# Feed-forward input products grouped by width within a 128-row chunk, and one normalisation moved ahead of another step

### What is the reference?

```
def layer_norm(x, g, b):
    xf = x.astype(jnp.float32)
    mu = jnp.mean(xf, -1, keepdims=True)
    var = jnp.mean(jnp.square(xf - mu), -1, keepdims=True)
    return (xf - mu) * lax.rsqrt(var + LN_EPS) * g + b

x = layer_norm(DEEPNORM_ALPHA * x + xa, ln_x_g[l], ln_x_b[l])      # "x2" in the kernel
ff = conv_ffn(x, ffn_in[l], ffn_conv_w[l], ffn_conv_b[l], ffn_out[l])
...
x = layer_norm_2(DEEPNORM_ALPHA_2 * x + y, ln_g[l, 1], ln_b[l, 1])  # "x5" in the kernel
y = swiglu_ffn(x, w1[l], w3[l], w2[l])

def swiglu_ffn(x, w1, w3, w2):
    return (jax.nn.silu(x @ w1) * (x @ w3)) @ w2
```

### What was edited?

Three edits are made.

1. The kind "D" is gone from `products`, and a function `double` takes its place for all of its calls. Per chunk `k` it issues first the four wide products with `whi` (s = 0 to 3), then the four narrow ones with `wlo`. The number of products, their operands and their places in `ps` are the same.
2. In `second_tile` the normalisation of tile 1's pieces 0 and 1 stands ahead of `tile_low` 3, no longer behind it.
3. The early `lo_to(153)` is gone; `lo_to(unit)` stands behind `tile_low` 4. For "x5" it has nothing left to do.

```diff
-D_BLOCK = [("D", s * P, P, 0, s * UNIT) for s in range(CB)]
...
-                            if kind == "D":
-                                o = ps[:, bank + at:bank + at + 2 * T]
-                                pe.matmul(o, whi[:, slot, k, c:c + P], hi[:, kc, :, :], start=first, stop=False,
-                                          skip_group_check=True)
-                                ins = pe.matmul(o[:, 0:T], wlo[:, slot, k, c:c + P], hi[:, kc, 0, :], start=False, stop=stop,
-                                                skip_group_check=True)
-                                continue
...
+            def double(bank, units, hi, first_of=None, turning=None):
+
+                for u in range(units):
...
+                    pe.wait_ge(lo_done, w.at("unit"))
+                    slot = (w.n["unit"] - 1) % SLOTS
+                    for k in range(CB):
+                        for s in range(CB):
+                            mm(ps[:, bank + s * UNIT:bank + s * UNIT + 2 * T], whi[:, slot, k, s * P:s * P + P],
+                               hi[:, CB * u + k, :, :], u + k == 0, False)
+                        for s in range(CB):
+                            x = mm(ps[:, bank + s * UNIT:bank + s * UNIT + T], wlo[:, slot, k, s * P:s * P + P],
+                                   hi[:, CB * u + k, 0, :], False, u + 1 == units and k + 1 == CB)
+                    x.then_inc(unit_done, 1)
...
                     else:
-                        products(D_BLOCK, 4, act_hl, None, 0)
+                        double(0, 4, act_hl)
                     pe.wait_ge(silu_used, w.at("used"))
-                    products(D_BLOCK, 4, act_hl, None, 2048)
+                    double(2048, 4, act_hl)
...
                 tile_deviation(1)
                 tile_low(name, act_h, act_l, 2)
+                tile_normal(name, 1, (0, 1))
                 tile_low(name, act_h, act_l, 3)
-                tile_normal(name, 1, (0, 1))
                 tile_low(name, act_h, act_l, 4)
+                lo_to(unit)
                 lo_to(unit + 1)
...
-                if c == 0:
-                    lo_to(153)
```

More of the change, by code:

```diff
@@ L971, in products @@
                     ins.then_inc(unit_done, 1)
+            def double(bank, units, hi, first_of=None, turning=None):
+                for u in range(units):
+                    if turning:
+                        for q in turning[1][u]:
+                            flip(turning[0], q)
+                    if first_of:
+                        pe.wait_ge(piece_ready, pieces(first_of, u + 1))
+                    pe.wait_ge(lo_done, w.at("unit"))
[8 more added lines that the diff above has]
+                    x.then_inc(unit_done, 1)
             def column(parts=F_BLOCK, units=4, hi=act_h, lo=act_l, first_of=None, chunk=0, last=True, turning=None):
```

### What does the profiler show before the change?

One profiled execution on the slowest core, in us unless ns is written; L12 is line 12 of the kernel. 1 busy time (PEld: TensorE's weight loads), 2 busy tenths in 40 slices (PEclk: granted clock), 3 DMA queues, 4 the chain that ended last, 5 costly groups with the idle time before them and its releaser, 6 DMA issues.

```text
span 3345.2 us, 43422 instructions
## 1 busy us (share of the span) xinstructions
PE 3280.6 (98%) x18557; PEld 2852.9 (85%) x18557; DVE 1998.9 (60%) x1622; ACT 1351.4 (40%) x898; POOL 0.2 (0%) x4
## 2 busy tenths in 40 slices
PE   8999999999989999999999999999999999999998
PEld 8988888887878888888888889799998888888886
DVE  6455666657677666675565675774455544444555
ACT  4333555433335444443333443343333444444332
POOL 0000000000000000000000000000000000000000
PEclk9999999999999999999999999999999999999999
DMA  7644556678436555555646455665445555555653
GB/s 260 215 156 159 175 191 230 210 251 293 161 114 205 195 176 178 199 188 194 220 161 206 160 168 186 208 209 168 164 158 194 193 185 188 187 177 190 197 190 138
DMA packets 309425, 635.60 MB, mean 190 GB/s; under 512 B 10889, under 2 KB 16821, under 8 KB 307125
## 3 DMA queue, kind: packets, MB, share of 16 engines
q1 hardware_dynamic: 296080, 587.50, 52.3%
q10 hardware_dynamic: 13220, 46.25, 3.8%
HBM read 618.51 MB, written 15.20 MB: 189 GB/s over the span
## 4 chain that ended last, share of the span: by engine, by line
PE 90%; DVE 5%; ACT 2%; issue 2%; DMA 1%; ACTq 0%; SPq 0%; DVEq 0%
PE ps L969 41%; PE ps L954 19%; PE ps L964 14%; PE ps L956 10%; PE ps L1015 6%; ACT whi L571 1%; PE ps L1019 1%; DMA wraw<-in_w_in 1%; DVE wlo L1476 1%; DVE l_a L2138 1%; DVE m_t L1529 0%; DVE tok L1686 0%; DVE tok L1691 0%; DVE alt_l L1529 0%; DVE tok L1529 0%
## 5 line engine op out<-in xcount | busy, mean ns | idle before, releaser
L1476 DVE TENSOR_TENSOR wlo<-wraw,whi 128x2048 fp32r<-128x2048 f32 x549 | 1244.8, 2279 | 759.6 <-ACT whi L571 750.6
L571 ACT ACTIVATE whi<-wraw 128x2048 fp32r<-128x2048 f32 x549 | 1042.1, 1906 | 1433.0 <-PE ps L969 640.1
L954 PE MATMUL ps<-act_hl,whi 128*128 128x512 f32 x2688 | 949.9, 399 | 0.0
L956 PE MATMUL ps<-act_hl,wlo 128*128 128x256 f32 x2688 | 754.9, 281 | 0.0
L969 PE MATMUL ps<-whi,act_hl 128*128 128x512 f32 x2128 | 661.9, 392 | 1.6 <-DVE wlo L1476 1.6
L954 PEld LDWEIGHTS ps<-act_hl,whi 128*128 128x128 f32 x2688 | 505.1, 188 | 126.0
L956 PEld LDWEIGHTS ps<-act_hl,wlo 128*128 128x128 f32 x2688 | 507.8, 189 | 0.0
L969 PEld LDWEIGHTS ps<-whi,act_hl 128*128 128x128 f32 x2128 | 396.4, 188 | 84.1 <-issue 1.9
L964 PE MATMUL ps<-act_hl,whi 128*128 128x256 f32 (+1 forms) x2400 | 440.1, 286 | 4.5 <-DVE wlo L1529 3.7
L969 PE MATMUL ps<-wlo,act_hl 128*128 128x512 f32 x1064 | 414.4, 389 | 0.0
L964 PEld LDWEIGHTS ps<-act_hl,whi 128*128 128x128 f32 (+1 forms) x2400 | 375.9, 192 | 7.1 <-issue 5.0
(11 more groups left out here) (326 smaller groups left out, 2606.2 us busy)
## 6 DMA issues: line engine op xcount, KB each, us to landing
wraw<-in_w_in SPq DMA_DIRECT2D x156, 1024.0 KB, 5.2
wraw<-in_w SPq DMA_DIRECT2D x132, 1024.0 KB, 5.2
wraw<-in_ffn_in SPq DMA_DIRECT2D x88, 1024.0 KB, 5.1
wraw<-in_ffn_out SPq DMA_DIRECT2D x44, 1024.0 KB, 5.1
wraw<-in_w_branch SPq DMA_DIRECT2D x16, 1024.0 KB, 5.2
wraw<-in_w_mix_out SPq DMA_DIRECT2D x16, 1024.0 KB, 5.8
wraw<-in_w_out SPq DMA_DIRECT2D x16, 1024.0 KB, 5.3
wraw<-in_xk SPq DMA_DIRECT2D x16, 1024.0 KB, 5.3
```

Of the source, the lines that this page charges most:

```text
L571: act.activation(whi[:, slot, k, c], wraw[:, slot, k, c], ACT.Copy).then_inc(hi_done, 1)
L954: pe.matmul(o, whi[:, slot, k, c:c + P], hi[:, kc, :, :], start=first, stop=False, skip_group_check=True)
L956: ins = pe.matmul(o[:, 0:T], wlo[:, slot, k, c:c + P], hi[:, kc, 0, :], start=False, stop=stop, skip_group_check=True)
L1476: dve.tensor_tensor(wlo[:, slot, k, c], wraw[:, slot, k, c], whi[:, slot, k, c].bitcast(F32), ALU.subtract).then_inc(lo_done, 1)
```

### How long did it take before?

| | us |
|---|---|
| median of 3 runs | 3348.28 |
| lowest, highest | 3347.46, 3348.9 |
| the profiled execution, its own time | 3347.13 |
| span of its trace, first to last instruction | 3345.2 |
| TensorE matmul busy | 3280.6 (98%) |
| TensorE weight load busy | 2852.9 (85%) |
| VectorE busy | 1998.9 (60%) |
| ScalarE busy | 1351.4 (40%) |
| mean granted TensorE clock | 0.993 |

### Faster or slower?

New time over old: 0.9956, so close to no change.

The changed kernel takes 3332.81 us (median of 5 runs, 3331.80 to 3333.38). The kernel before has 3347.46 us over the 5 runs now at hand. The ratio is 0.9956, with a 95% interval of 0.9942 to 0.9971: 14.7 us less (10 to 19 by the interval), where 12.6 were forecast. The forecast of 3335.7 us is 2.9 us too high, and the time lies inside the range.

What follows compares the result with a forecast made beforehand. TensorE, multiplying in 98% of the span, was taken as the bound. Grouping 6.9, first network's wait 2.1 and second's 3.6 summed to 12.6 us off the median 3348.28: 3335.7 us, range 3328.1 to 3339.9 (8 in 10: 3328 to 3343).

Steps and rivals of the forecast that it cites:

- What bounds the kernel: In the input products TensorE is busy in all of 45.20 us a round, so only its products' spacing counts.
- The grouping: Input products of `double`: a group of four pairs costs 1403 ns against 1413.3, saving 6.9 us over 672 groups.
- The sign given for the first narrow product: In the changed profile, the first narrow product of each group in `double` should take about 114 ns.
- The debt in full: Low end for `double`: the whole 27.7 ns fall due once a group and 7 come back; 4.2 us saved.
- the 6.7 ns: High end for `double`: changing width there and back costs a group what it costs a pair now; 13.5 us saved.
- Steps in `ps`: Input products: stepping to other 512 columns costs nothing; a rival had it cost 18.0 us, 3360.6 in all, slower outcomes 0.06.
- Any order of widths the same: Rival on input products: the mix costs the same in whatever order, only 5.7 us saved, 3342.6 us; chance 0.15.
- The normalisation: Ahead of piece 4's transposes: starting it before `tile_low` 3 cuts TensorE's waits from 4.18 to 2.09 and 2.62 to 0.53 us.
- the rival of a wait that is merely moved: In `gate_apart`, unit 3's products wait for `tile_low` 3 as long as the transposes did; 3341.4 us, chance 0.04.
- The clock, second network: Behind the 0.53 us wait of "x5" the clock stays at 1.00, gaining 1.5 us more, 3.6 us in all.
- The clock, first network: Behind the 2.09 us wait of "x2" the clock falls again, so 2.1 us gained; at most about 3.1.
- `lo` of unit 153: VectorE, "x2": removal from the early place brings nothing; its 2.29 us behind `tile_low` 4 cost nothing, some 0.4 wait at full clock.

Runs made afterwards that it cites:

- sixteen: Changed kernel with all sixteen wide products of a unit ahead of its sixteen narrow ones: median 3326.94 us, ratio 0.9941 to the kernel before.
- turning units: Changed kernel with sixteen wide then sixteen narrow products in one unit, narrow first in the next, so width changes once a unit: input stretch 466.79 us.

### Why was the prediction right, and where it missed?

**What bounds the kernel.** Right: TensorE is busy in all of every input stretch, and only the order of its products changed the length; the order on VectorE did not (474.88 us with edits 2 and 3 alone).

**The grouping.** The forecast was 1403 ns a group and 6.9 us; measured are 1403.3 ns and 6.7 us. Building the group from two changes of width that the trace already held was sound at this size: the pieces were put at 930 and 473 ns and measure 929.2 and 474.2. The sign given for the first narrow product, about 114 ns, missed: it takes 117.5, and the other three give back the rest. The debt in full, which made the low end, and the 6.7 ns, which made the high end, are each what another size pays for one there and back: 20 ns from groups of eight on, 6.7 for pairs. The groups of two show that the pieces can't be used for every size.

**Steps in `ps`.** Priced at nothing; right, by two runs.

**Any order of widths the same.** This rival had 0.15 and fell: seven orders with the same products and weight loads gave seven lengths from 466.79 to 474.88 us. The rule of the Trainium skill on load time ("TensorE: Matmul & The Clock Gate", "LDWEIGHTS (loading the stationary operand)") may hold for a load by itself, but what I concluded from it for the order of products was wrong by these lengths.

**The normalisation.** The waits were forecast at 2.09 and 0.53 and are 2.11 and 0.54 us. Unit 3 had no wait for `tile_low` 3, so the rival of a wait that is merely moved is out.

**The clock, second network.** Forecast 3.6 us, measured 3.57.

**The clock, first network.** This is the term that missed. I let the clock fall again behind the remaining wait and took 2.1 us; it stayed, and the stretch gave 3.20. The value I took is the other of two that occur: with the clock down, the same order gives 29.08 us, which is 2.0 below the kernel before. So the term fits four of the ten profiled executions, and the high end of 3.1 the others. The step that missed is reading the fall of the clock from the length of the wait alone, with 1.58 and 2.23 us on either side: at the same 2.1 us both occur, and what parts them is when the wait came.

**`lo` of unit 153.** Taking it from the residual sums gave nothing, as forecast. In its new place it was forecast free with the clock low, with a wait of about 0.4 us with the clock high; measured 0.25. That holds for this kernel: where the wait ahead of it is filled, it costs 1.9 us. TensorE has no other wait up to 1005 us, so the later load of unit 157 cost nothing.

**The sum.** 12.6 forecast, 13.5 in the touched stretches. The difference is the clock of the first network (1.1) less 0.2 of the grouping. The rest, up to the 14.7 between the medians, is 1.2 us and lies within the interval; no part of the change is shown to cause it. The median of the kernel before moves as much: it was 3348.28 in the first three runs, and 3347.46, 3347.57 and 3346.01 in the later sets.

### What carries over to other kernels?

Where one engine is busy in all of a stretch, divide the stretch by the count of products and compare with runs of one shape: a few nanoseconds a product, times thousands, were worth as much here as the two waits (6.7 and 6.8 us), and the order of the products was free to choose. The pieces of a new order can often be found in the trace at the seams between stages, but an order with other run lengths than the seams must be measured. And a wait should be valued with what the clock does behind it: the same wait of 2.1 us cost 1.2 us more in four executions of ten. Filling it with work that is ready left a wait of 1.1 us, and the clock stayed in both executions profiled.

### What did the runs show of the hardware?

What the mix of wide (512 columns) and narrow (256) products costs over runs of one shape, 226.7 + 119.95 ns a pair. The first three columns of numbers come from the length of the stretches, the last two from the distances between starts, averaged over the first network's stretch: by how much a run of wide products goes over 226.7 ns each, and by how much the narrow run stays under 119.95 each.

| order | stretch us | extra ns a pair | extra ns for one there and back | wide run over | narrow run under |
|---|---|---|---|---|---|
| pairs | 474.88 | 6.7 | 6.7 | 9.6 | 2.9 |
| groups of two | 468.16 | 1.7 | 3.4 | 12.9 | 9.5 |
| groups of three (one of four) | 469.85 | 2.9 | 9.4 | 16.3 (23.2) | 8.2 (9.0) |
| groups of four | 471.52 | 4.2 | 16.7 | 22.4 | 5.6 |
| groups of eight | 469.28 | 2.5 | 20 | 27 | 7 |
| sixteen | 467.60 | 1.3 | 20 | 27 | 7 |
| turning units | 466.79 | 0.7 | 21 | 26 | 6 |

From eight on the price of one there and back is constant, as a debt paid in full. From eight to four it falls little, from four to two faster than the runs shorten, and it has its lowest value at two, lower than for single products. The last two columns show where that comes from: the wide run owes less the shorter it is, all the way down, but what the narrow run gives back does not follow it. It is largest behind runs of two and three and smallest behind a single product, and a group of four gives back 5.6 ns among fours and 9.0 among threes. I had not expected that, and its cause stays open: the runs show that it isn't the place in `ps`, but not what in TensorE holds the debt.

The same wait of 2.1 us was followed by a granted clock of 0.50 in four profiled executions and of 1.00 in six. In the four it ended 36.2 to 36.8 us after the clock's last return to 1.00, in the six 34.7 to 35.8 us. A clock that fell cost 1.2 us each time (29.08 against 27.88 us).
